# A decoder trunk of two layers: a fourth buffer for the indexer's rectified scores, and the last share of the down projection added by VectorE at the border of the layers

## The chip, the cores and the metric

The kernel runs on one core of one Trainium2 chip. The metric is the device time of one execution in microseconds (us). All arithmetic is float32; the large products are made of three products of a high and a low part each (wh, wl for the weights, xgh, xgl and the like for the activations), so that every weight block needs a split: ScalarE copies it rounded to wh, and VectorE or GpSimd (POOL in the profile) subtracts to get wl.

## The reference

```python
for l in range(DEPTH):                       # DEPTH = 2, SEQ = 512, D_MODEL = 1024
    h = rms_norm(x, attn_norm[l])
    x = x + token_mix(h, ...)                # GLA, DSA and MLA head groups, one w_in, one w_out
    h = rms_norm(x, mlp_norm[l])
    x = x + squared_relu_mlp(h, w_up[l], w_down[l])

# in the DSA head group of token_mix, per block of 128 queries:
    rel = relu(einsum('bqhd,bsd->bqhs', iq, ik))        # 8 indexer heads of 32
    score = einsum('bqhs,bqh->bqs', rel, iw)            # weighed and summed over the heads
    score = where(key_pos <= q_pos, score, NEG_INF)
    _, idx = top_k(score, 128)                          # the keys that the query attends to

def squared_relu_mlp(h, w_up, w_down):                  # D_FF = 4096
    return square(relu(h @ w_up)) @ w_down
```

## The kernel before

Activations lie transposed: x is 8 blocks of 128 features by 512 positions. The weights come as a stream of units of 128x1024, two buffers deep. In a layer units 0 to 23 are the input projection (UNITS: iq0, iq1, small, three of dv, cq = 6, ckv = 7, dq0 = 8, dq1 = 9, dk0, dk1, gq0, gq1, gk0, gk1 = 15, gg0 to gg3, four of gv), then 8 of the output projection, then four groups of 8 up and 8 down units. A unit is 24 matmuls of 512 columns on TensorE, three for each of 8 blocks k (L510 to L512 in the input projection, L889 to L891 in the MLP). The split of unit u+2 follows the end of unit u: ScalarE's copy at L944, then the low part, by VectorE at L1267, or by POOL at L458 for units 8 to 25 (POOL_LOW with AHEAD). Everything is ordered by hand, each engine running its own program in order and waiting on counting semaphores.

**The indexer.** It stands between units 5 and 9. There are 24 pairs i of a query block and a head (REL; 512 columns for i = 0 to 7, 384 for 8 to 15, 256 for 16 to 23), in six groups g of four. `relevance(g)` on TensorE (L644) makes four score blocks in banks 2 to 5, once all four are vacant; it stands midway in unit 6 (g = 0), behind unit 6 (1), midway in 7 (2), behind 7 (3), midway in 8 (4), and behind unit 8 and two statistics (5). `relevant(g)` on ScalarE (L1043) rectifies each into one of three buffers, rel[i % 3], after weighing i-3 has used that buffer, and frees the bank. `weighted(g)` on VectorE (L1393) adds it, times the head's weight, to the scores in sel. Below, relu i and weighing i are these. On ScalarE the relus of groups 3 and 4 stand around the gate's Exp and Ln, on VectorE weighings 16 to 19 stand behind both scans of the gate (L1470, L1472).

In each later unit u VectorE evacuates u (L1322 or its like), takes 2 to 4 steps of max and replace over the scores (L1342, L1346) and then does the norms and rotations of the heads: `mla_turn` (L1364, L1365), `mla_queries` (L1371, L1373), `dsa_queries` (L1354). After units 14 and 15 it is L1512 and `mla_keys` (L1379 to L1384), whose second operation, L1381, frees the bank of mk0 or mk1. TensorE's `mla_v` (L611) fills these banks again, ahead of units 16 and 17.

**The border of the layers.** In the last down group VectorE's `share` multiplies block d by rb (L1688) into rsb, POOL's `add_share` adds it to x (L476), ScalarE makes the high part of x for the next layer (L951) and its square (L957), VectorE the low part xgl (L1280) in `gained_low`, and POOL sums the squares in lnb (L437). Unit 0 of the next layer waits for xgl block by block.

Of the kernel before, what the change touches and what calls it, by code (L numbers as in the profile page):

```python
# [17 lines left out]
ALU = mybir.AluOpType  # L18
ACT = mybir.ActivationFunctionType

P = 128
T = 512
D = 1024
KB = D // P
# [6 lines left out]
GLA_H, GLA_DK, GLA_DV, RANK, TAU, CHUNK = 4, 64, 128, 16, 16.0, 64  # L31
H, DH = 4, 64
IDX_H, IDX_D = 8, 32
MIXED = [0, 1, 6, 7, 2, 3, 4, 5]
MIX_OF = [("gla", 0), ("gla", 1), ("out", 0), ("out", 1), ("gla", 2), ("gla", 3), ("out", 2), ("out", 3), ("out", 4)]
TOPK = min(256, T // 4)
# [15 lines left out]
GROUPS = D_FF // (8 * P)  # L52
# [153 lines left out]
def build_trunk(nc, x_in, stream, params, consts, out):  # L206
    with ExitStack() as ctx:
# [6 lines left out]
        def place(name, shape, dt=F32, at=None):  # L214
            words = int(np.prod(shape[1:]))
            off = cursor[0] if at is None else at
            if at is None:
                cursor[0] += (4 * words + 31) // 32 * 32
                assert cursor[0] <= base + 207 * 1024, (name, cursor[0] - base)
            t = nc.alloc_sbuf_tensor_at(name, list(shape), dt, offset=off)  # L220
            return t, off
# [29 lines left out]
        rel, _ = place("rel", [P, 3, T])  # L251
        st, _ = place("st", [P, NCHUNK, 2, GLA_DV], at=a0)
        sct, _ = place("sct", [P, 2, TB, P], at=a0 + 8192)
        gg, _ = place("gg", [P, GLA_H, T])
        sel, _ = place("sel", [P, SEL_AT[4]])
        dvt, _ = place("dvt", [P, TB, DVW])
        pb, pb0 = place("pb", [P, 2, T])
# [38 lines left out]
        def probs_t(j, n=T):  # L296

            return (ptb[:, 0, 0:n], ptb[:, 1, 0:n], pt2[:, 0:n], pt3[:, 0:n])[j % PLANES]

        def opening_square(k):  # L300

# [122 lines left out]
        @block.gpsimd  # L424
        def _(pool):
            pool.memset(ones[:], 1.0).then_inc(ones_ready.sem, 1)

            def sum_square(l, half, k):

                e = half * KB + k  # L430
                pool.wait_ge(*sq_ready.at(l, e))
                if k == 0:
                    alone(pool)
                    op = pool.tensor_copy(lnb[:], sqb[:, k % 2])
                else:
                    pool.wait_ge(*sq_summed.at(l, e - 1))
                    op = pool.tensor_tensor(lnb[:], lnb[:], sqb[:, k % 2], ALU.add)  # L437
                op.then_inc(sq_summed.sem, 1)

            pool.wait_ge(x_loaded[5], 16)  # L440
            pool.wait_ge(x_loaded[7], 16)
            pool.dma_start(con[:], consts).then_inc(const_loaded, 16)
            pool.dma_start(par[:, W_GATE:N_PAR], params[0][:, W_GATE:N_PAR]).then_inc(par_loaded, 16)
            for l in range(DEPTH):

                pool.wait_ge(*x_ready.at(l, -1))
                alone(pool)
                pool.memset(glrs[:], 0.0).then_inc(padded.sem, 1)
                pool.wait_ge(*padded.at(l, 0))
                alone(pool)  # L450
                pool.memset(cqn[QK:P, 1], 0.0).then_inc(padded.sem, 1)
                pool.wait_ge(*padded.at(l, 1))
                alone(pool)
                pool.memset(gqp[:], 0.0).then_inc(zeroed.sem, 1)
                pool.wait_ge(*lo_ready.at(l, POOL_LOW[0] + AHEAD - 1))
                for u in POOL_LOW:
                    pool.wait_ge(*hi_ready.at(l, u + AHEAD))
                    pool.tensor_tensor(wl[:, u % 2], raw[:, u % 2], wh[:, u % 2], ALU.subtract)\  # L458
                        .then_inc(lo_ready.sem, 1)
                    if u == 19:  # L460
                        pool.wait_ge(*B.filled(l, "mv1"))
                        alone(pool)
                    if u in (19, 21):
                        pool.memset(ke[:, (u - 19) // 2], 0.0).then_inc(zeroed.sem, 1)
                for k in range(KB):
                    sum_square(l, 1, k)

                final = l == DEPTH - 1
                if not final:
                    pool.wait_ge(*xl_ready.at(l, 2 * KB - 1))  # L470
                    pool.dma_start(par[:], params[l + 1]).then_inc(par_loaded, 16)

                def add_share(g, d):

                    pool.wait_ge(dn_freed[d % 2].sem, l * 16 + g * 4 + (d // 2 + 2))
                    pool.tensor_tensor(x[:, d], x[:, d], rsb[:, d % 2], ALU.add).then_inc(x_ready.sem, 1)  # L476

                with pool.Fori(0, GROUPS - 1) as g:
                    for d in range(KB):
                        add_share(g, d)  # L480
                for d in range(KB - final):
                    add_share(GROUPS - 1, d)
                    if d >= 1 and not final:
                        sum_square(l + 1, 0, d - 1)
                if not final:
                    sum_square(l + 1, 0, KB - 1)


        @block.tensor
# [445 lines left out]
        def _(act):  # L935
# [48 lines left out]
            for l in range(DEPTH):  # L984
# [51 lines left out]
                def relevant(g):  # L1036

                    for i in range(4 * g, 4 * g + 4):
                        n = (REL[i][0] + 1) * P
                        act.wait_ge(*B.filled(l, f"rel{i}"))  # L1040
                        if i >= 3:
                            act.wait_ge(*rel_used.at(l, i - 3))
                        act.activation(rel[:, i % 3, 0:n], B[f"rel{i}"][:, 0:n], ACT.Relu)\  # L1043
                            .then_inc(*B.on_read(f"rel{i}"))

                def tasks(u):
# [206 lines left out]
        def _(vec):  # L1253
# [10 lines left out]
            def low_part(s, hi_wait):  # L1264

                vec.wait_ge(*hi_wait)
                vec.tensor_tensor(wl[:, s], raw[:, s], wh[:, s], ALU.subtract).then_inc(lo_ready.sem, 1)  # L1267
# [9 lines left out]
            def gained_low(l, half, k, dst_h, dst_l, g):  # L1277

                vec.wait_ge(*xh_ready.at(l, half * KB + k))
                vec.scalar_tensor_tensor(dst_l[:, k], x[:, k], gain(g + k), dst_h[:, k],  # L1280
                                         ALU.mult, ALU.subtract).then_inc(xl_ready.sem, 1)

            vec.wait_ge(gains_loaded, 16)
            def sum_square(k):
                vec.wait_ge(*sq_ready.at(0, k))
                if k == 0:
                    op = vec.tensor_copy(lnb[:], opening_square(k))
                else:
                    vec.wait_ge(*sq_summed.at(0, k - 1))
                    op = vec.tensor_tensor(lnb[:], lnb[:], opening_square(k), ALU.add)  # L1290
                op.then_inc(sq_summed.sem, 1)
# [12 lines left out]
            for l in range(DEPTH):  # L1304
# [8 lines left out]
                def after(ins, sem, value):  # L1313

                    ins.then_inc(sem, 1)
                    vec.wait_ge(sem, value)
# [69 lines left out]
                def weighted(g):  # L1386

                    for i in range(4 * g, 4 * g + 4):
                        qb, h = REL[i]
                        n = (qb + 1) * P  # L1390
                        dst = scores_of(qb)
                        vec.wait_ge(*B.freed(l, f"rel{i}"))
                        after(vec.scalar_tensor_tensor(dst, rel[:, i % 3, 0:n], iws[:, qb - 1, h:h + 1],  # L1393
                                                       causal(qb) if h == 0 else dst, ALU.mult, ALU.add),
                              rel_used.sem, rel_used.at(l, i)[1])

# [286 lines left out]
                def share(g, p, s, lows=True):  # L1683

                    vec.wait_ge(dn_filled[s].sem, l * 16 + g * 4 + p + 1)

                    vec.wait_ge(x_ready.sem, l * 32 + g * 8 + p * 2 + (7 + s))
                    vec.tensor_tensor(rsb[:, s], B.t[s][:], rb[:], ALU.mult).then_inc(dn_freed[s].sem, 1)  # L1688
                    if lows:
                        low_part(s, (hi_ready.sem, l * N_UNIT + g * 16 + p * 2 + (N_IN + N_OUT + 8 + AHEAD + 1 + s)))  # L1690
# [20 lines left out]
                hidden_group(GROUPS - 1)  # L1711
                if l < DEPTH - 1:
                    vec.wait_ge(par_loaded, 16 * l + 32)
                    for d in range(KB):
                        share(GROUPS - 1, d // 2, d % 2)
                        if d >= 1:
                            gained_low(l + 1, 0, d - 1, xgh, xgl, G_ATTN)
                    gained_low(l + 1, 0, KB - 1, xgh, xgl, G_ATTN)
                else:
                    for d in range(KB):  # L1720
                        share(GROUPS - 1, d // 2, d % 2, lows=d < KB - AHEAD)
                    vec.wait_ge(*dn_freed[1].at(l, GROUPS * 4 - 1))
                    vec.tensor_tensor(x[:, KB - 1], x[:, KB - 1], rsb[:, 1], ALU.add).then_inc(last_added, 1)
# [119 lines left out]
```

## Time and profile before

| | |
|---|---|
| median of 3 runs | 1255.1 us (1255.06 to 1255.46) |
| the profiled execution | 1255.26 us, of it span 1253.5 us |
| TensorE (PE) busy | 1237.1 us, 99% of the span |
| VectorE (DVE) busy | 751.8 us, 60% |
| ScalarE (ACT) busy | 528.8 us, 42% |
| POOL busy | 217.1 us, 17% |
| chain that ended last | PE 92%, ACT 3%, DVE 3%, issue 1%, DMA 1% |
| granted TensorE clock | 0.9 or more of full speed in each of 40 slices |

Matmuls of TensorE are pipelined: one of 512 columns is shown with 0.39 us, and they start 0.227 us apart. A busy TensorE in the table thus says little of short waits; these are read from the starts. The second layer begins at about 628 us of the span. "Unit", "relu", "weighing" and "relevance" with a time below are those of the second layer.

### The profile page before, as it was taken

To read this page: it belongs to the slowest core of one execution; us is meant where nothing else is said; L and a number is where in the kernel's file an instruction comes from. 1 tells how busy PE (TensorE), PEld (TensorE's weight loads), DVE (VectorE), ACT (ScalarE), POOL (GpSimd) and SP (SyncE) were. 2 spreads that over 40 slices of the span, in tenths; PEclk is the share of its full clock that TensorE was granted. 3 is DMA by queue.
4 is the path that set the end of the run, shared out by engine and by line. 5 is a ranking of instruction groups with operands and counts; after the bars stand their busy time and mean duration, and the time that the engine had idled before them with its cause. 6 is when DMAs were issued, how large, how long until landed. Compare 5 with 4: busy or idle time off the path is not lost.

```text
span 1253.5 us, 17688 instructions
## 1 busy us (share of the span) xinstructions
PE 1237.1 (99%) x5956; PEld 973.9 (78%) x5956; DVE 751.8 (60%) x1233; ACT 528.8 (42%) x858; POOL 217.1 (17%) x141
## 2 busy tenths in 40 slices
PE   9999999999999999999999999999999999999998
PEld 7766876688888888888886668767888888888887
DVE  6689868644644554544756898685446445445444
ACT  5674438644223224224436643586432242232331
POOL 1122330020120110200621334200201102102002
PEclk9999999999999999999999999999999999999999
DMA  6212220033233223323222212201232223233223
GB/s 245 86 51 67 68 85 2 18 101 123 92 101 100 98 86 100 100 88 99 98 85 85 67 51 85 68 2 40 95 100 87 99 100 101 84 100 100 96 94 111
DMA packets 30720, 108.36 MB, mean 86 GB/s; under 512 B 3536, under 2 KB 3536, under 8 KB 30672
## 3 DMA queue, kind: packets, MB, share of 16 engines
q1 hardware_dynamic: 29520, 103.82, 24.9%
q0 software_dynamic: 432, 2.86, 0.6%
q10 hardware_dynamic: 720, 1.07, 0.3%
q8 instruction: 27, 0.44, 0.1%
q14 instruction: 21, 0.17, 0.0%
HBM read 105.64 MB, written 2.10 MB: 86 GB/s over the span
## 4 chain that ended last, share of the span: by engine, by line
PE 92%; ACT 3%; DVE 3%; issue 1%; DMA 1%; ACTq 0%; DVEq 0%
PE bank L889 19%; PE bank L890 19%; PE bank L891 19%; PE bank L510 6%; PE bank L512 6%; PE bank L511 6%; PE bank L533 2%; PE bank L532 2%; PE bank L531 2%; PE bank L546 2%; PE bank L772 2%; PE bank L784 1%; PE bank L799 1%; PE bank L750 1%; DMA x<-in_x 1%
## 5 line engine op out<-in xcount | busy, mean ns | idle before, releaser
L944 ACT ACTIVATE wh<-raw 128x1024 fp32r<-128x1024 f32 x191 | 201.6, 1055 | 382.7 <-PE bank L891 246.5
L1267 DVE TENSOR_TENSOR wl<-raw,wh 128x1024 fp32r<-128x1024 f32 x155 | 241.2, 1556 | 75.8 <-ACT wh L944 75.7
L889 PE MATMUL bank<-hh,wl 128*128 128x512 f32 x512 | 200.0, 391 | 0.0
L889 PE MATMUL bank<-xmh,wl 128*128 128x512 f32 x512 | 199.3, 389 | 0.0
L891 PE MATMUL bank<-hl,wh 128*128 128x512 f32 x512 | 199.2, 389 | 0.0
L890 PE MATMUL bank<-xmh,wh 128*128 128x512 f32 x512 | 199.2, 389 | 0.0
L891 PE MATMUL bank<-xml,wh 128*128 128x512 f32 x512 | 199.2, 389 | 0.0
L890 PE MATMUL bank<-hh,wh 128*128 128x512 f32 x512 | 199.2, 389 | 0.0
L476 POOL TENSOR_TENSOR x<-x,rsb 128x512 f32<-128x512 f32 x63 | 83.3, 1322 | 589.3 <-DVE rsb L1688 589.3
L510 PE MATMUL bank<-xgh,wl 128*128 128x512 f32 x368 | 151.3, 411 | 3.6 <-DVE xgl L1280 3.4
L1677 DVE TENSOR_TENSOR sqb<-tf 128x512 f32<-128x512 f32 x64 | 44.3, 692 | 181.6 <-ACT hh L1230 181.6
L512 PE MATMUL bank<-xgl,wh 128*128 128x512 f32 x368 | 143.5, 390 | 0.0
L511 PE MATMUL bank<-xgh,wh 128*128 128x512 f32 x368 | 143.5, 390 | 0.0
L458 POOL TENSOR_TENSOR wl<-raw,wh 128x1024 fp32r<-128x1024 f32 x36 | 86.0, 2389 | 235.1 <-ACT wh L944 235.1
L1228 ACT ACTIVATE tf<-bank 128x512 f32<-128x512 f32 x64 | 38.3, 598 | 203.3 <-PE bank L891 203.3
L1688 DVE TENSOR_TENSOR rsb<-bank,rb 128x512 f32<-128x512 f32 x64 | 44.3, 691 | 128.7 <-PE bank L891 126.5
L889 PEld LDWEIGHTS bank<-hh,wl 128*128 128x128 f32 x512 | 96.1, 188 | 20.4 <-issue 0.5
L889 PEld LDWEIGHTS bank<-xmh,wl 128*128 128x128 f32 x512 | 96.1, 188 | 20.4 <-DVE xml L1280 0.4
L890 PEld LDWEIGHTS bank<-hh,wh 128*128 128x128 f32 x512 | 96.1, 188 | 20.3 <-issue 0.5
L891 PEld LDWEIGHTS bank<-hl,wh 128*128 128x128 f32 x512 | 96.1, 188 | 20.1
L891 PEld LDWEIGHTS bank<-xml,wh 128*128 128x128 f32 x512 | 96.1, 188 | 20.0
L890 PEld LDWEIGHTS bank<-xmh,wh 128*128 128x128 f32 x512 | 96.1, 188 | 19.8
(215 smaller groups left out, 1641.5 us busy)
## 6 DMA issues: line engine op xcount, KB each, us to landing
raw<-in_stream SPq DMA_DIRECT2D x191, 512.0 KB, 3.3
out_y<-x SPq DMA_DIRECT2D x8, 256.0 KB, 3.6
x<-in_x ACTq DMA_DIRECT2D x4, 256.0 KB, 6.9
x<-in_x SPq DMA_DIRECT2D x4, 256.0 KB, 7.2
con<-in_consts POOLq DMA_DIRECT2D x1, 976.5 KB, 5.2
par<-in_params POOLq DMA_DIRECT2D x1, 916.0 KB, 5.0
par<-in_params POOLq DMA_DIRECT2D x1, 896.0 KB, 6.9
raw<-in_stream SPq DMA_DIRECT2D x2, 256.0 KB, 4.2
```

Of the source, the lines that this page charges most:

```text
L458: pool.tensor_tensor(wl[:, u % 2], raw[:, u % 2], wh[:, u % 2], ALU.subtract)\
L476: pool.tensor_tensor(x[:, d], x[:, d], rsb[:, d % 2], ALU.add).then_inc(x_ready.sem, 1)
L510: pe.matmul(bank[:], wk_l, act_h[:, k], start=(n == 0), stop=False)
L511: pe.matmul(bank[:], wk_h, act_h[:, k], start=False, stop=False)
L512: m = pe.matmul(bank[:], wk_h, act_l[:, k], start=False, stop=last)
L889: pe.matmul(B.t[s][:], wl[:, s, n_block(k)], src_h[:, k], start=(k == 0), stop=False)
L890: pe.matmul(B.t[s][:], wh[:, s, n_block(k)], src_h[:, k], start=False, stop=False)
L891: m = pe.matmul(B.t[s][:], wh[:, s, n_block(k)], src_l[:, k], start=False, stop=(k == KB - 1))
L944: act.activation(wh[:, s], raw[:, s], ACT.Copy).then_inc(hi_ready.sem, 1)
L1267: vec.tensor_tensor(wl[:, s], raw[:, s], wh[:, s], ALU.subtract).then_inc(lo_ready.sem, 1)
L1677: vec.tensor_tensor(sqb[:, s], tf[:, s], tf[:, s], ALU.mult).then_inc(hid_ready.sem, 1)
L1688: vec.tensor_tensor(rsb[:, s], B.t[s][:], rb[:], ALU.mult).then_inc(dn_freed[s].sem, 1)
```

## The change

The indexer has RELS = 4 buffers: three in rel and a fourth, rel_last, in the place of gg, which is first written at unit 16. Relu i waits for weighing i-4 and writes buffer i % 4.

At the border POOL leaves out its last add and sums squares 6 and 7 at the end. VectorE makes xgl 6 ahead of the last share, then the share, the add to x that POOL had, the low part of unit 1 of the next layer, and xgl 7. The add waits for POOL's adds before it (x_ready) and for its own share (down_freed1).

```diff
+RELS = 4
-        gg, _ = place("gg", [P, GLA_H, T])
+        gg, gg0 = place("gg", [P, GLA_H, T])
+        rel_last, _ = place("rel_last", [P, T], at=gg0)
+        def relu_of(i, n):
+
+            return rel[:, i % RELS, 0:n] if i % RELS < RELS - 1 else rel_last[:, 0:n]
...
-                for d in range(KB - final):
+                for d in range(KB - 1):
                     add_share(GROUPS - 1, d)
                     if d >= 1 and not final:
                         sum_square(l + 1, 0, d - 1)
                 if not final:
-                    sum_square(l + 1, 0, KB - 1)
+                    for d in (KB - 2, KB - 1):
+                        sum_square(l + 1, 0, d)
...
-                        if i >= 3:
-                            act.wait_ge(*rel_used.at(l, i - 3))
-                        act.activation(rel[:, i % 3, 0:n], B[f"rel{i}"][:, 0:n], ACT.Relu)\
+                        if i >= RELS:
+                            act.wait_ge(*rel_used.at(l, i - RELS))
+                        act.activation(relu_of(i, n), B[f"rel{i}"][:, 0:n], ACT.Relu)\
...
-                        after(vec.scalar_tensor_tensor(dst, rel[:, i % 3, 0:n], iws[:, qb - 1, h:h + 1],
+                        after(vec.scalar_tensor_tensor(dst, relu_of(i, n), iws[:, qb - 1, h:h + 1],
...
-                    for d in range(KB):
+                    for d in range(KB - 1):
                         share(GROUPS - 1, d // 2, d % 2)
                         if d >= 1:
                             gained_low(l + 1, 0, d - 1, xgh, xgl, G_ATTN)
+                    gained_low(l + 1, 0, KB - 2, xgh, xgl, G_ATTN)
+                    share(GROUPS - 1, 3, 1, lows=False)
+                    vec.wait_ge(*dn_freed[1].at(l, GROUPS * 4 - 1))
+                    vec.wait_ge(*x_ready.at(l + 1, -2))
+                    vec.tensor_tensor(x[:, KB - 1], x[:, KB - 1], rsb[:, 1], ALU.add).then_inc(x_ready.sem, 1)
+                    low_part(1, hi_ready.at(l + 1, 1))
                     gained_low(l + 1, 0, KB - 1, xgh, xgl, G_ATTN)
```

On VectorE, at the end of the first layer's last down group, before (rsb is a share, wl a low part of weights, xgl a low part of x):

```order
443 L1688 TENSOR_TENSOR rsb<-bank,rb 128x512
444 L1267 TENSOR_TENSOR wl<-raw,wh 128x1024
445 L1280 SCALAR_TENSOR_TENSOR xgl<-x,par,xgh 128x512
446 L1688 TENSOR_TENSOR rsb<-bank,rb 128x512
447 L1267 TENSOR_TENSOR wl<-raw,wh 128x1024
448 L1280 SCALAR_TENSOR_TENSOR xgl<-x,par,xgh 128x512 x2
449 L1267 TENSOR_TENSOR wl<-raw,wh 128x1024 x3
```

and now:

```order
449 L1695 TENSOR_TENSOR rsb<-bank,rb 128x512
450 L1274 TENSOR_TENSOR wl<-raw,wh 128x1024
451 L1287 SCALAR_TENSOR_TENSOR xgl<-x,par,xgh 128x512 x2
452 L1695 TENSOR_TENSOR rsb<-bank,rb 128x512
453 L1729 TENSOR_TENSOR x<-x,rsb 128x512
454 L1274 TENSOR_TENSOR wl<-raw,wh 128x1024
455 L1287 SCALAR_TENSOR_TENSOR xgl<-x,par,xgh 128x512
456 L1274 TENSOR_TENSOR wl<-raw,wh 128x1024 x3
```

The seventh xgl moved ahead of the last share, and the add to x stands between that share and the low part.

On POOL at the same place, before (x is an add of a share, lnb a sum of squares):

```order
42 L476 TENSOR_TENSOR x<-x,rsb 128x512
43 L437 TENSOR_TENSOR lnb<-lnb,sqb 128x512
44 L476 TENSOR_TENSOR x<-x,rsb 128x512
45 L437 TENSOR_TENSOR lnb<-lnb,sqb 128x512 x2
46 L448 MEMSET glrs 128x512
```

and now:

```order
42 L482 TENSOR_TENSOR x<-x,rsb 128x512
43 L443 TENSOR_TENSOR lnb<-lnb,sqb 128x512 x3
44 L454 MEMSET glrs 128x512
45 L457 MEMSET cqn 32x512
46 L460 MEMSET gqp 128x2048
```

The last add is gone, and three sums stand one behind the other. In the indexer no engine's order changes, only the buffer and what a relu waits for.

## Rows read from the trace of the kernel before

**Rows 1.** Waits of TensorE, whole span: who waited for whom, us in total, times, longest.
```profile
PE bank L644 <- ACT rel L1043: 4.1, 4, 1.5
PE bank L510 <- DVE xgl L1280: 3.4, 4, 1.0
```

**Rows 2.** Timeline of PE at the border: start us, us, what, idle before and releaser.
```profile
628.58 0.39 PE L510 MATMUL bank<-xgh,wl 128*128 128x512 f32 x1
...
632.44 0.39 PE L512 MATMUL bank<-xgl,wh 128*128 128x512 f32 x1
...
636.16 0.40 PE L510 MATMUL bank<-xgh,wl 128*128 128x512 f32 x1
```

**Rows 3.** Timelines of DVE, POOL and ACT at the border.
```profile
624.44 2.05 DVE L1267 TENSOR_TENSOR wl<-raw,wh 128x1024 fp32r<-128x1024 f32 x1 [0.40 <-ACT wh L944]
...
625.36 2.27 POOL L437 TENSOR_TENSOR lnb<-lnb,sqb 128x512 f32<-128x512 f32 x1
...
626.41 1.77 DVE L1280 SCALAR_TENSOR_TENSOR xgl<-x,par,xgh 128x512 fp32r<-128x512 f32 x1
...
630.80 3.96 POOL L437 TENSOR_TENSOR lnb<-lnb,sqb 128x512 f32<-128x512 f32 x2
...
630.88 0.73 ACT L951 ACTIVATE xgh<-x,par 128x512 fp32r<-128x512 f32 x1 [1.03 <-POOL x L476]
...
631.85 3.46 DVE L1280 SCALAR_TENSOR_TENSOR xgl<-x,par,xgh 128x512 fp32r<-128x512 f32 x2
```

**Rows 4.** Timelines in the indexer; the row of 669.90 is of the last chain.
```profile
668.99 2.40 POOL L458 TENSOR_TENSOR wl<-raw,wh 128x1024 fp32r<-128x1024 f32 x1 [31.12 <-ACT wh L944]
...
669.90 2.05 DVE sel L1393
...
672.77 0.93 PE L644 MATMUL bank<-ikr,iqT 32*128 32x384 f32 x8 [0.57 <-ACT rel L1043]
...
689.29 0.38 ACT L1043 ACTIVATE rel<-bank 128x256 f32<-128x256 f32 x1 [1.64 <-DVE sel L1393]
...
689.82 0.71 PE L644 MATMUL bank<-ikr,iqT 32*128 32x256 f32 x8 [1.45 <-ACT rel L1043]
...
690.70 2.42 POOL L458 TENSOR_TENSOR wl<-raw,wh 128x1024 fp32r<-128x1024 f32 x1 [10.52 <-ACT wh L944]
...
690.79 0.69 DVE L1322 TENSOR_TENSOR dqr<-bank,rb 128x512 f32<-128x512 f32 x1
...
696.32 1.10 PE L546 MATMUL bank<-sqb,con 128*128 128x512 f32 x2
```

**Rows 5.** Timelines of DVE and POOL behind the indexer, units 8 to 12.
```profile
693.97 0.75 DVE L1477 SCALAR_TENSOR_TENSOR cqn<-cqn,par,rsb 128x512 f32<-128x512 f32 x1 [2.49 <-ACT rsb L1021]
...
703.47 0.68 DVE L1364 TENSOR_TENSOR tf<-tf,con 32x512 f32<-32x512 f32 x1
...
705.77 2.36 POOL L458 TENSOR_TENSOR wl<-raw,wh 128x1024 fp32r<-128x1024 f32 x1 [5.19 <-ACT wh L944]
...
710.66 0.68 DVE L1371 TENSOR_TENSOR tf<-tf,qT 32x512 f32<-32x512 f32 x1
...
727.07 0.69 DVE L1371 TENSOR_TENSOR tf<-tf,qT 32x512 f32<-32x512 f32 x1
```

**Rows 6.** Timelines of POOL, DVE and PE around units 14 to 16.
```profile
744.85 0.74 DVE L1379 SCALAR_TENSOR_TENSOR kT<-bank,par,rsb 64x512 f32<-64x512 f32 x1 [0.77 <-ACT rsb L1035]
745.61 0.76 DVE L1381 SCALAR_TENSOR_TENSOR kT<-bank,par,rsb 64x512 f32<-64x512 f32 x1
...
748.93 2.39 POOL L458 TENSOR_TENSOR wl<-raw,wh 128x1024 fp32r<-128x1024 f32 x1 [5.66 <-ACT wh L944]
...
749.32 1.03 PE L611 MATMUL bank<-par,ckvn 128*128 128x256 f32 x4
...
753.37 0.76 DVE L1381 SCALAR_TENSOR_TENSOR kT<-bank,par,rsb 64x512 f32<-64x512 f32 x1
...
755.67 0.59 PE L611 MATMUL bank<-par,ckvn 128*128 128x256 f32 x2
```

## The prediction

> **What bounds the kernel now.** I read the waits of TensorE first, then the timelines of four engines at the places the change can reach. TensorE ends last almost everywhere: its list of waits is a few microseconds long, and two entries lead it, ScalarE's rectified scores (4.1 us in four waits) and VectorE's low parts of x (3.4 us in four) [rows 1]. The change goes at these two. The question is what is late next, so VectorE and POOL in the seventy microseconds behind the indexer matter as much as the waits themselves.
>
> **The lock between VectorE and GpSimd** decides both halves. At the border POOL's sum takes 2.27 us and VectorE's xgl 1.77 us [rows 3], where an operation of xgl's kind and size alone takes 0.75 (L1477 [rows 5]). They exclude one another and take turns: VectorE's low part of 624.44 ends at 626.49; POOL's sum can only then run and ends at 627.63, 1.2 us on; xgl, waiting since 626.41, ends 0.55 us behind that, at 628.18 [rows 3]. The same in the indexer: POOL's low part runs from 668.99 to 671.39, and a weighing from 669.90, which takes 2.05 us and so ends 0.56 us behind it [rows 4]. An instruction with a PSUM operand is not held: the evacuation of 690.79 takes 0.69 us under POOL's low part of 690.70 [rows 4]. Operations with two SBUF inputs on 32 or 96 partitions (L1364, L1371, L1373) never meet a POOL instruction in this trace. The cost of one that does lies between nothing and a full wait to POOL's end; I take the wait, since the nearest rows (weighing and xgl, also with two SBUF inputs) wait.
> The Trainium skill, page "SBUF — State Buffer", section "SBUF: two separate sides", says that the pair is an exclusive lock: a DVE instruction with two SBUF inputs and a GpSimd one that reads SBUF contend for it, and whoever starts first holds it for its whole instruction. The trace agrees (2.05 us for the weighing). By that rule the operations not seen here wait too, which speaks against this change; if they didn't, the time would be that of rival A.
>
> **The border.** Before: 18 matmuls run from 628.58 to 632.44, 0.227 us apart, so the seventh k should start at 632.67 and unit 1 at 632.44 + 7 x 0.227 = 634.03. It starts at 636.16 [rows 2]: the border costs 2.13 us. The cause is the order on VectorE: the last share, a low part, and only then xgl 6 and 7 from 631.85 for 3.46 us, in turn with POOL's two sums from 630.80 [rows 3].
> After, xgl 6 follows xgl 5 (628.18). POOL's sum 6 has no add ahead of it, waits since 627.6, goes first and ends at 629.4; xgl 6 ends at 629.4 + 0.55 = 629.95, well ahead of 632.67. The share, 0.69, ends at 630.6 and VectorE's own add (512 columns from SBUF, 0.68 as in L1371 [rows 5]) at 631.3, where POOL's ended at 630.8: x 7 is 0.5 later. ScalarE's copy (0.73 [rows 3]) ends at 632.05; it lies beside the low part of unit 1, some 1.2 us as POOL is idle, 631.3 to 632.5. xgl 7, 0.75, ends at 633.2; the square for POOL's last sum is there at 632.6, just too late to take the lock from it. TensorE wants xgl 7 at 633.35. So the wait goes: **gain 2.1 us**, by a margin of 0.15; if the sum comes first, xgl 7 is 1.2 late and the gain is 1.0. Unit 1's low part is due at 634.03. POOL's last sum ends no later than before, and its memsets behind it have no one waiting.
>
> **The fourth buffer, what it removes in each layer.** Relu i waits for weighing i-4 instead of i-3. Two waits matter. Relu 7 waited for weighing 4, held until 671.95; it now follows relu 6. Relevance 2, at 672.77 behind 0.57 us of idle time, starts about 0.7 sooner. Relu 19 waited 1.64 us, until 689.29, for weighing 16, which stands behind both scans on VectorE [rows 4]; it now follows relu 18, in a ScalarE chain that is itself 1.0 earlier (0.7 from TensorE, 0.3 from relu 15's wait). Relevance 5 stood idle 1.45 us, until 689.82; start to start that is 1.6, so it runs at 689.82 - 1.6 - 0.7 = 687.5, and relu 19 (686.6) is done by then. Another 0.3 goes at the statistic of 696.32 [rows 4], which stood behind a square on ScalarE. TensorE is then **2.6 us ahead**, and so are ScalarE's splits and POOL's low parts, which start 1.3 us behind a TensorE unit's end. No instruction is added on any queue.
>
> **What it brings up.** VectorE does not come along. Before, each POOL low part lay under an evacuation and the max and replace steps, whose single input is not held (705.77 + 2.36 = 708.1, and the first two-input operation is L1371 at 710.66 [rows 5]). Six such low parts follow, of which rows show the first and the last. VectorE's shift against before:
> - Unit 10: the low part starts at 690.70 - 2.7 = 688.0 and holds weighing 17 to 690.4; 17, 18, 19 (0.5 each) and the evacuation end at 692.6. L1477, which waited 2.49 us for ScalarE until 693.97 [rows 5], starts at 692.6: shift -1.4.
> - Unit 11, at 695.4, holds one of weighings 20 to 23 until 698.1: +2.0, shift +0.6.
> - Unit 12, 705.77 - 2.6 = 703.1 to 705.5: L1364, at 703.47 + 0.6 = 704.1, waits: +1.2, shift +1.8.
> - Unit 13, one unit of 8.9 us later, 712.1 to 714.4: L1371, at 710.66 + 1.8 = 712.5, waits: +1.7, shift +3.5.
> - Unit 14 likewise, +1.5, less 0.4 of small gaps. Unit 15, to 732.3: L1371 at 727.07 + 4.7 = 731.8 waits 0.4. Shift +5.0. Here it rests: the low part ends where the two-input work begins.
> - Another gap of 0.3 vanishes; unit 17 (748.93 - 2.6 = 746.3 to 748.7 [rows 6]) holds L1512 by 0.3 to 0.5; the idle 0.77 before L1379 vanishes [rows 6]. Shift at the keys **+4.3**.
> What hangs on it: TensorE's mla_v, whose bank L1381 frees. First pair: free at 745.61 + 0.76 = 746.37, used at 749.32, slack 2.95. Second: free at 753.37 + 0.76 = 754.13, used at 755.67, **slack 1.54** [rows 6]. The first now starts at 746.37 + 4.3 = 750.7 (+1.4), the second at 754.13 + 4.3 = 758.4, **+2.75 us** against before. For the gate units behind it VectorE has little work and TensorE is bound by itself, so the lateness stays. Layer 0 has the same timetable 620.9 us earlier, so twice 2.75 = 5.5.
>
> **The sum** is made against the profiled execution's 1255.26 us (span 1253.5 and 1.76 around it; the median of the runs is 1255.1): 1255.26 - 2.1 + 5.5 = **1258.6 us**.
>
> **Rivals.**
> A, VectorE keeps up: the operations on 32 and 96 partitions are not held, and its shift at L1381 stays under -1.1. Then 2.6 per layer is kept: 1255.26 - 2.1 - 5.2 = 1247.9. For it: the waits removed are real. Against: every two-input operation that met a POOL low part waited.
> B, in part: some holds miss and the shift is between -1 and +2. The layer changes by shift less 1.54, -2.5 to +0.5: some 1250 to 1254.
> C, worse: one more low part of 2.4 us in each layer falls into two-input work: 1261 to 1263. Nothing in the rows asks for it.
> D, the border gives 1.0 instead of 2.1: +1.1 on any of these.
> The forecast is itself the case on the slow side, one mechanism: POOL's low part, now early, in VectorE's two-input work. It decides at a shift of 1.54, where a layer turns from gain to loss.
>
> **How the numbers follow.** The forecast's case, with or without D, 55%: holds smaller or larger by 1 us per layer give 1256 to 1261. B 20%, A 18%, C 7%. A measurement tells about 0.2% from no change, 1252.6 to 1257.8. Of the forecast's case three in ten lie inside that, the rest above; with C slower 45%. Of B more than half lies below; with A faster 30%. Same 25%. The range for eight in ten is 1248.5 to 1261; the likeliest case alone has 1256 to 1261.
>
> **What would show it.** Border: no wait of L510's matmuls for xgl, unit 1 at 634.0 plus what layer 0 moved. Indexer: no wait of relevance for rel, and a weighing 17 of over 2 us. Then L1364 and L1371 with 1.3 to 2.4 us instead of 0.68 under POOL's low parts, and new waits of TensorE at mla_v for VectorE's kT, about 4 us at the first and 1.3 at the second in each layer. I am wrong if L1364 and L1371 keep 0.68 us while a low part runs (then A), and wrong in sign if the waits at mla_v sum to less than the 2.6 us gained ahead of them.

## The result, and the profile after

| | before | changed |
|---|---|---|
| median (lowest to highest) | 1255.29 us (1255.06 to 1257.28) | 1260.01 us (1259.35 to 1260.99) |
| changed / before | 1 | 1.0034 (95%: 1.0021 to 1.0047) |
| profiled execution, its span | 1255.26, 1253.5 us | 1260.79, 1259.0 us |
| granted TensorE clock, mean | 1.0 | 0.996 |

The changed kernel is 4.7 us slower. The prediction had said 3.3 us slower; 1260.0 lies in its range. The change as a whole is small, 0.34%, and outside the 95% interval of no change. Both waits that the change was aimed at are gone, and a larger one stands in their place. The lines of the kernel named before have moved down by 6 or 7 (L510 is now L517, L611 is L618, L644 is L651, L1364 is L1371, L1371 is L1378, L1381 is L1388).

**The waits.** The three largest waits of TensorE in the changed kernel (us in total, times, longest), which answer to [rows 1]:

```profile
PE bank L618 <- DVE kT L1388: 7.7, 2, 3.8
PE bank L791 <- DVE pb L1612: 1.7, 2, 0.9
PE bank L517 <- DVE xgl L1287: 1.5, 2, 0.8
```

Relevance no longer waits for a rectified score, and of the low parts of x only the two waits at the kernel's start are left (1.5 us of 3.4). New is mla_v, which waits for VectorE's kT once in each layer, 3.8 us each time.

**The border.** The timelines of PE, DVE and POOL, answering to [rows 2, 3]. Everything stands 4.48 us later than before, since layer 0 lost that much ahead of it.

```profile
633.06 0.39 PE L517 MATMUL bank<-xgh,wl 128*128 128x512 f32 x1
...
637.82 0.39 PE L517 MATMUL bank<-xgh,wl 128*128 128x512 f32 x1
638.50 0.39 PE L517 MATMUL bank<-xgh,wl 128*128 128x512 f32 x1
```

```profile
630.89 3.47 DVE L1287 SCALAR_TENSOR_TENSOR xgl<-x,par,xgh 128x512 fp32r<-128x512 f32 x2
...
635.00 0.69 DVE L1729 TENSOR_TENSOR x<-x,rsb 128x512 f32<-128x512 f32 x1
635.61 1.22 DVE L1274 TENSOR_TENSOR wl<-raw,wh 128x1024 fp32r<-128x1024 f32 x1
636.74 0.75 DVE L1287 SCALAR_TENSOR_TENSOR xgl<-x,par,xgh 128x512 fp32r<-128x512 f32 x1
...
637.05 1.59 POOL L443 TENSOR_TENSOR lnb<-lnb,sqb 128x512 f32<-128x512 f32 x1 [3.23 <-ACT sqb L964]
```

Unit 0 starts at 633.06 and unit 1 at 638.50, 5.44 us later, which is 24 matmuls 0.227 us apart. Before, it was 628.58 to 636.16, 7.58 us: 2.14 us are gained. The last xgl is done at 637.49, 0.33 ahead of its use at 637.82, and POOL's last sum came in behind it, not ahead of it: it is shown with 1.59 us and ends at 638.64, 1.15 behind the end of xgl. Less the 4.48, xgl 7 ends at 633.0 (forecast 633.2).

**Behind the indexer.** Timelines of PE, POOL and DVE in layer 1, answering to [rows 4 to 6]. Here 4.48 - 2.14, about 2.35 us, are to be taken off to compare with before.

```profile
689.96 0.71 PE L651 MATMUL bank<-ikr,iqT 32*128 32x256 f32 x8
690.32 2.52 POOL L464 TENSOR_TENSOR wl<-raw,wh 128x1024 fp32r<-128x1024 f32 x1 [8.48 <-ACT wh L951]
690.59 3.04 DVE L1400 SCALAR_TENSOR_TENSOR sel<-rel,iws,sel 128x256 f32<-128x256 f32 x2
...
694.80 0.74 DVE L1484 SCALAR_TENSOR_TENSOR cqn<-cqn,par,rsb 128x512 f32<-128x512 f32 x1
...
705.56 2.36 POOL L464 TENSOR_TENSOR wl<-raw,wh 128x1024 fp32r<-128x1024 f32 x1 [5.53 <-ACT wh L951]
706.06 2.41 DVE L1371 TENSOR_TENSOR tf<-tf,con 32x512 f32<-32x512 f32 x1
...
714.49 2.36 POOL L464 TENSOR_TENSOR wl<-raw,wh 128x1024 fp32r<-128x1024 f32 x1 [6.57 <-ACT wh L951]
714.97 2.42 DVE L1378 TENSOR_TENSOR tf<-tf,qT 32x512 f32<-32x512 f32 x1
...
724.10 2.22 DVE L1378 TENSOR_TENSOR tf<-tf,qT 32x512 f32<-32x512 f32 x1
...
734.45 0.81 DVE L1378 TENSOR_TENSOR tf<-tf,qT 32x512 f32<-32x512 f32 x1
...
752.30 0.76 DVE L1388 SCALAR_TENSOR_TENSOR kT<-bank,par,rsb 64x512 f32<-64x512 f32 x1
```

Relevance 5 starts without a wait. Then the 32-partition operations take 2.41, 2.42 and 2.22 us instead of 0.68, each lying over a low part of POOL's and ending half a microsecond behind it (705.56 + 2.36 = 707.92 and 706.06 + 2.41 = 708.47), until the fourth meets only the end of one (0.81).

**At mla_v.** The timeline of PE at all four places, both layers:

```profile
129.87 2.08 PE L618 MATMUL bank<-par,ckvn 128*128 128x256 f32 x4 [3.83 <-DVE kT L1388]
...
139.25 1.02 PE L618 MATMUL bank<-par,ckvn 128*128 128x256 f32 x4
...
753.12 1.40 PE L618 MATMUL bank<-par,ckvn 128*128 128x256 f32 x4 [3.84 <-DVE kT L1388]
...
761.18 1.02 PE L618 MATMUL bank<-par,ckvn 128*128 128x256 f32 x4
```

The first mla_v of a layer waits; the second, which was to wait 1.3 us, does not. Yet it is later than forecast. Against before (755.67 [rows 6], and in layer 0, 620.89 us earlier, 134.78) the second is 139.25 - 134.78 = 4.47 us late in layer 0 and 761.18 - 2.35 - 755.67 = 3.16 in layer 1. With the border: 4.47 - 2.14 + 3.16 = 5.5 us, and the span grew from 1253.5 to 1259.0. So the whole difference is at these three places.

What made the second late shows in the granted clock. Windows of the changed kernel, TensorE alone (stretch: its us, PE busy and matmuls, granted clock as a share of full, DMA share, GB/s):

```profile
126.00:129.00 3.00, 0.04 (x1) 1.00 0.04 4
129.00:130.00 1.00, 0.13 (x1) 0.60 0.84 233
130.00:136.00 6.00, 6.00 (x14) 0.50 0.13 49
136.00:137.00 1.00, 1.00 (x6) 0.99 0.00 0
749.00:753.00 4.00, 0.28 (x1) 1.00 0.18 50
753.00:754.00 1.00, 0.88 (x5) 0.92 0.81 320
754.00:757.00 3.00, 3.00 (x9) 0.50 0.00 1
757.00:758.00 1.00, 1.00 (x6) 0.87 0.00 0
```

TensorE comes out of the 3.8 us of idle time at half clock, or falls to it just behind (1.2 of 2.4 GHz), for over six microseconds in layer 0 and over three in layer 1. From the first mla_v to the second are 9.38 and 8.06 us, where before, at full clock and without a wait, it was 755.67 - 749.32 = 6.35 [rows 6]. The unit between them is then slower than VectorE's work, which frees the second bank at 760.82 in layer 1, so the second mla_v finds its bank free. The forecast had no such term.

### The profile page after: what moved, and what is told of

Read it like the earlier page. It is cut to its first block, busy times and chain, and to the rows that moved or that the text cites. A ratio compares the mean times of both kernels' runs of the same rounds, so it can differ in the third digit from the quotient of the medians.

```text
span 1259.0 us, 17687 instructions
## 1 busy us (share of the span) xinstructions
PE 1241.2 (99%) x5956; PEld 977.5 (78%) x5956; DVE 769.1 (61%) x1234; ACT 528.4 (42%) x858; POOL 215.3 (17%) x140
## 4 chain that ended last, share of the span: by engine, by line
PE 83%; DVE 10%; issue 4%; ACT 2%; DMA 1%; ACTq 0%; DVEq 0%
PE bank L896 18%; PE bank L898 18%; PE bank L897 18%; PE bank L517 4%; PE bank L518 4%; PE bank L519 4%; PE bank L540 2%; PE bank L539 2%; PE bank L538 2%; PE bank L779 1%; DVE sel L1400 1%; DVE sel L1353 1%; PE bank L791 1%; PE bank L806 1%; DVE tf L1378 1%
## 5 line engine op out<-in xcount | busy, mean ns | idle before, releaser
L517 PE MATMUL bank<-xgh,wl 128*128 128x512 f32 x368 | 152.9, 416 | 1.6 <-DVE xgl L1287 1.5
```

Of the source, the lines that this page charges most:

```text
L517: pe.matmul(bank[:], wk_l, act_h[:, k], start=(n == 0), stop=False)
```

## The experiments

All ran beside the kernel before, whose median was 1255.2 to 1255.4 us there.

**border_only: the border's part alone**, on the kernel before:

```diff
-                    for d in range(KB):
+                    for d in range(KB - 1):
                         share(GROUPS - 1, d // 2, d % 2)
...
+                    gained_low(l + 1, 0, KB - 2, xgh, xgl, G_ATTN)
+                    share(GROUPS - 1, 3, 1, lows=False)
...
```

> Only the border of the layers is changed; the indexer keeps three buffers. My theory: the 2.1 us that TensorE lost at the border go and nothing comes up behind them, 1253.2 us; no wait of TensorE for xgl at the border, no wait at mla_v. Rival (VectorE's add makes block 7 later and the sums collide with xgl): gain of 1.0 or less, 1254.3 or more.

Measured: 1252.94 us (1252.72 to 1253.24), ratio 0.9979 (0.9969 to 0.9988). The border gives 2.2 us against the 1255.2 beside it, as worked out from the one row where unit 1 was late. Of TensorE's waits, relevance's is whole again, and that of the low parts is only at the start:

```profile
PE bank L645 <- ACT rel L1044: 4.1, 4, 1.5
PE bank L511 <- DVE xgl L1281: 2.2, 2, 1.2
```

**fourth_only: the fourth buffer alone**, the changed kernel with the lines above undone:

> Only the fourth buffer; the border is as before. My theory: all of the loss is the fourth buffer's, +4.5 us in the first layer and +3.2 in the second as the profile of the changed kernel shows, 1262.9 us, with TensorE's wait at mla_v of 3.8 us in each layer and a halved clock behind it. Rival (the border part costs time, or the two parts act on one another): about 1260.

Measured: 1263.46 us (1261.79 to 1265.4), ratio 1.0063 (1.0045 to 1.008), with the wait at mla_v as in the changed kernel (7.7 us in two). The loss is all the fourth buffer's. It is 3.4 us above the changed kernel by medians and 2.6 by the spans of the profiled executions (1261.6, 1259.0), where the border alone gave 2.2; executions of this kernel are 3.6 us apart, so the medians don't tell the two apart. The traces account for the rest. Here the clock stands at half for over six microseconds in both layers:

```profile
129.00:135.00 6.00, 4.93 (x12) 0.50 0.28 90
754.00:760.00 6.00, 5.04 (x12) 0.50 0.26 87
```

From the first mla_v to the second it takes 8.95 and 8.85 us, 17.80 in all, against 9.38 + 8.06 = 17.44 in the changed kernel: 0.4 of the 2.6. And the one execution of this kernel with a mean clock of 0.997 took 1261.79 us, where the three of the changed kernel with that clock took 1259.35 to 1259.52: 2.3 to 2.4 apart.

**pool_after: POOL's low parts held back**, the changed kernel with one wait more:

```diff
                     pool.wait_ge(*hi_ready.at(l, u + AHEAD))
+                    if 8 <= u <= 15:
+                        pool.wait_ge(*B.freed(l, UNITS[u]))
                     pool.tensor_tensor(wl[:, u % 2], raw[:, u % 2], wh[:, u % 2], ALU.subtract)\
```

> The changed kernel, but POOL starts the low part that follows units 8 to 15 only when VectorE has evacuated that unit, so that it lies under the max and replace steps again. Same work, one wait more on POOL. My theory (POOL's early low part holds VectorE's two-input work): L1371 and L1378 back to 0.68 us, no wait at mla_v, 2.6 us gained per layer and 2.1 at the border, 1247.9 to 1249 us. Rival 1 (VectorE has too much work in this stretch whatever POOL does): waits at mla_v stay above 2 us, 1257 or more. Rival 2 (the relus that run ahead cost by themselves): 1257 or more.

Measured: 1248.03 us (1247.92 to 1248.21), ratio 0.9939 (0.9922 to 0.9955). A wait added to POOL takes 12 us off the changed kernel, and no other run is faster. The timelines of DVE, POOL and PE in layer 1:

```profile
697.53 0.68 DVE L1373 TENSOR_TENSOR tf<-tf,con 32x512 f32<-32x512 f32 x1
...
700.41 1.47 DVE L1351 MAX8 m<-sel 128x8 f32<-128x384 f32 x3
...
700.64 2.41 POOL L466 TENSOR_TENSOR wl<-raw,wh 128x1024 fp32r<-128x1024 f32 x1 [5.05 <-DVE dkn L1331]
...
704.72 0.68 DVE L1380 TENSOR_TENSOR tf<-tf,qT 32x512 f32<-32x512 f32 x1
...
742.21 1.03 PE L620 MATMUL bank<-par,ckvn 128*128 128x256 f32 x4
```

POOL now waits for VectorE's evacuation (dkn) and works under the max and replace steps behind it, which have a single input: the three max steps of 700.41 lie over its low part of 700.64 and take the same 1.47 us as in the kernel before. The 32-partition operations are back at 0.68 us, and no mla_v waits. This also shows the cause of the 2.4 us: they are the same operations on the same data, with POOL's instruction moved away. And 1248.0 is rival A's price, 1247.9, so the gain of 2.6 us per layer was real and was given back behind it.

**three_pool: the same wait without the fourth buffer**, on border_only:

> Border changed, three buffers, and POOL waits for VectorE's evacuation of units 8 to 15. My theory: with three buffers POOL's low parts were where they should be, so the wait alone gives nothing, 1252.7 to 1253.2 us, as with the border alone (1252.9); the gain of POOL's wait exists only together with the fourth buffer. Rival (POOL's wait is a gain by itself, and the fourth buffer is worth less than 5 us): under 1252.

Measured: 1253.15 us (1253.01 to 1253.41), ratio 0.9979 (0.9969 to 0.9989), against 1252.94 without the wait. Holding POOL back is worth nothing by itself. It pays only where the fourth buffer has brought POOL early, so the 12 us are what the holds and the half clock behind them cost, and not something that the kernel before paid too.

**relu19_late and relu7_late: one old wait put back** into the changed kernel. In the first, only the last relu of the long chain waits as before (with 7 in place of 19 in the second):

```diff
-                            act.wait_ge(*rel_used.at(l, i - RELS))
+                            act.wait_ge(*rel_used.at(l, i - (3 if i == 19 else RELS)))
```

> The changed kernel, but relu 19 still waits for weighing 16, so that only the early wait (relu 7) and relu 15's go. My theory: ScalarE's chain, POOL's low parts and VectorE's work all move up by the same 1.0 us, nothing meets that did not meet before; TensorE gains 1.0 per layer, no wait at mla_v: 1255.2 - 2.2 - 2.0 = 1251.0 us. Rival (any move of the indexer against VectorE costs, or the fourth buffer as such): 1255 or more.

Measured: 1251.19 us (1251.03 to 1251.4), ratio 0.9961 (0.9947 to 0.9975). A wait of TensorE that was removed is put back, and the kernel is 8.8 us faster. TensorE's list has it, second behind the waits at the kernel's start:

```profile
PE bank L651 <- ACT rel_last L1050: 2.3, 2, 1.2
```

and mla_v is no longer in it: the 32-partition operations take 0.68 us, since POOL's low parts are 1.6 us later again.

> The changed kernel, but relu 7 still waits for weighing 4; relu 19 is free. My theory: TensorE and POOL's low parts are 1.9 us ahead behind the indexer instead of 2.6, and VectorE comes to rest at the end of POOL's low parts, which are now 0.7 later; so mla_v is later still than in the changed kernel, by 0.5 to 1 us per layer: 1261 to 1262.5 us, although a wait less is removed. Rival (the loss grows with what is gained ahead): less loss than the changed kernel, 1257 to 1259.

Measured: 1261.97 us (1261.09 to 1262.93), ratio 1.0046 (1.003 to 1.0063). Here the wait that comes back is small (0.6 us), too little to move POOL's low parts out of the 32-partition operations, so the layer pays both. Waits and timelines of DVE and PE:

```profile
PE bank L618 <- DVE kT L1388: 7.7, 2, 3.8
PE bank L651 <- ACT rel_last L1050: 1.2, 2, 0.6
```

```profile
707.22 2.42 DVE L1371 TENSOR_TENSOR tf<-tf,con 32x512 f32<-32x512 f32 x1
...
754.29 2.01 PE L618 MATMUL bank<-par,ckvn 128*128 128x256 f32 x4 [3.83 <-DVE kT L1388]
```

The two together show that what decides is the moment at which POOL's low parts come: by the prediction's terms TensorE is 2.6 - 1.6 = 1.0 us ahead in the first and 2.6 - 0.7 = 1.9 in the second; the one loses nothing behind the indexer, the other all of its lead and more.

**filled and half_filled: TensorE kept busy in its wait.** The same matmuls of an unused product, 14 and 6 of them, ahead of the first mla_v of each layer, into a bank that is overwritten afterwards:

```diff
                 mla_k_stat(1)
+                weights_ready(l, 16)
+                pe.wait_ge(*B.vacant(l, "gg0"))
+                for n in range(14):
+                    pe.matmul(B["gg0"][:], wh[:, 0, n_block(n % KB)], xgh[:, n % KB], start=True, stop=True)
                 mla_v(0)
```

> The changed kernel, but TensorE runs 14 matmuls into the free bank of unit 16 ahead of mla_v(0), where it stood idle; their result is overwritten. My theory (the idle time of 3.8 us makes the clock fall to half for the matmuls behind it): granted clock 1.0 throughout, unit 16 at 5.4 us, a second wait of about 1.3 us at mla_v(1) instead, +2.75 us per layer: 1258.7 us. Rival (the clock falls for another reason): clock 0.5 behind mla_v all the same, 1260 us.

Measured: 1259.11 us (1258.84 to 1259.28), ratio 1.0027 (1.0017 to 1.0038): 28 matmuls added, and 0.9 us less than the changed kernel, whose lowest execution is 1259.35. Timeline and windows of PE:

```profile
130.08 1.13 PE L618 MATMUL bank<-par,ckvn 128*128 128x256 f32 x4 [0.71 <-DVE kT L1392]
...
137.83 1.13 PE L618 MATMUL bank<-par,ckvn 128*128 128x256 f32 x4 [1.15 <-DVE kT L1392]
```

```profile
130.00:134.00 4.00, 3.92 (x17) 1.00 0.24 92
```

The clock stays whole, the first mla_v still waits for VectorE, and now the second does as well, 1.15 us; that is the forecast's wait of 1.3. From the first to the second are 7.75 us, where the forecast had 758.4 - 750.7 = 7.7. Layer 1 has the same (1.15 and 7.75). The changed kernel has 9.38 in layer 0 and 8.06 in layer 1: the half clock costs 1.6 and 0.3 us there.

> As with 14 matmuls ahead of mla_v(0), but with 6, so that TensorE stands idle some 2.5 us there instead of 3.8 (none) and 0.7 (14). Where the clock falls after 3.8 us and not after 1.45 us, this place lies between. My theory says only that the loss by the clock comes from idle time: either clock 1.0 and the time of the run with 14, 1259.1 us, or a fall that is shorter or as long as without, 1259.1 to 1260.0. Against it: a clock that falls more than in the changed kernel.

Measured: 1259.23 us (1258.91 to 1260.72), ratio 1.0031 (1.0019 to 1.0043). Timeline, and windows as before:

```profile
129.83 1.87 PE L618 MATMUL bank<-par,ckvn 128*128 128x256 f32 x4 [2.51 <-DVE kT L1392]
...
137.88 1.02 PE L618 MATMUL bank<-par,ckvn 128*128 128x256 f32 x4
```

```profile
126.00:130.00 4.00, 1.49 (x7) 1.00 0.25 70
130.00:134.00 4.00, 4.00 (x11) 0.57 0.18 66
```

With 2.5 us of idle time the clock falls too, for over three microseconds in each layer, and what it costs mostly lies where the second wait would have been (7.75 us with it, 8.05 here, 7.87 in layer 1). A fallen clock costs only what it adds beyond the next wait. Two other executions of this kernel have a mean clock of 0.999, as high as undisturbed ones of the kernel before, so behind 2.5 us of idle time the clock seems not to fall in every execution; there is no trace of those two.

**mlav_later: more slack instead of less delay**, the changed kernel with mla_v moved one unit back:

```diff
-                mla_v(0)
                 unit(16)
-                mla_v(1)
+                mla_v(0)
                 unit(17)
+                mla_v(1)
```

> The changed kernel, but TensorE runs each mla_v one unit later (behind units 16 and 17). The holds of VectorE by POOL stay, only the first operation that ran into them has 6 us more. My theory (the loss is the slack at mla_v, nothing else): no wait there, clock 1.0, L1371 and L1378 still 2.4 us; the 2.6 per layer come through less 0.5 at unit 18, whose bank VectorE frees late: 1248 to 1249.5 us. Rival (VectorE's lateness is passed on at other places all the same): 1253 or more.

Measured: 1252.17 us (1252.04 to 1253.79), ratio 0.997 (0.9957 to 0.9982). This missed, by some 3 us. The wait at mla_v is gone, but not the lateness of VectorE, and units 17 and 18 themselves need banks that it frees. Timeline of PE:

```profile
752.62 0.47 PE L517 MATMUL bank<-xgh,wl 128*128 128x512 f32 x1 [0.44 <-DVE kinv L1462]
...
760.41 0.47 PE L517 MATMUL bank<-xgh,wl 128*128 128x512 f32 x1 [1.00 <-DVE gg L1329]
```

That is 1.44 us of idle time per layer. From the first mla_v to the end of unit 18 it takes 14.8 us where the next run takes 12.7, so 2.1 are lost, and twice that is what separates the two.

The profiled execution took 1253.79 us and the other five 1252.04 to 1252.25. Its clock stands at half for over three microseconds at the very start of the first layer, where TensorE had waited 0.99 and then 1.76 us for the low parts of x:

```profile
12.00:15.00 3.00, 3.00 (x8) 0.50 0.61 189
```

Executions of the kernel before that are some 1.5 us above the rest have a mean clock of 0.998, as this one does.

**both: mla_v later and POOL held back:**

> POOL waits for VectorE's evacuation and mla_v stands one unit later. My theory: each alone removes the loss, so together they give no more than the better one: 1247.9 to 1248.2 us.

Measured: 1248.16 us (1247.92 to 1248.29), ratio 0.9935 (0.9919 to 0.9952). With VectorE in time, where mla_v stands makes no difference (1248.03 without). So the 4.0 us between mlav_later and this run are the holds', through the two waits above.

## Why the prediction was right, and where it was short

**The border: right.** Forecast 2.1, 2.14 in the trace, 2.2 as a run of its own. The doubt whether POOL's sum takes the lock first (rival D) was settled by the rows: xgl 7 went first.

**The lead of TensorE: right.** Relevance 5 at 687.61 on before's clock, forecast 687.5.

**The holds: right, nearly one by one.** A hold is what an operation of VectorE's takes longer under an instruction of POOL's. Start times less 2.35 us, against the forecast: L1484 (L1477 before) 692.45 for 692.6; L1371 703.71 for 704.1; L1378 712.62, 721.75 and 732.10 for 712.5, 721.6 (718.05 in the trace before, and the shift of 3.5) and 731.8; the bank free at 750.71 for 750.7; the first mla_v at 750.77 for 750.7. What rows of before didn't show, whether a 32-partition operation is held, was decided for the wait, and it waits. The rule of the Trainium skill (page "SBUF — State Buffer", section "SBUF: two separate sides") makes no exception for few partitions, and the trace agrees: 2.41 us for 0.68. pool_after shows the cause by moving POOL's instruction, relu19_late by moving everything, and three_pool shows that POOL's wait by itself gives nothing.

**The size: short by 1.7 us in layer 0 and by 0.4 in layer 1.** The step that failed is the last term of the sum, "+2.75 us" at the second mla_v. VectorE's part of it was as forecast (in filled, the one with the clock kept whole, the second waits 1.15 us, and the interval is 7.75). Missing was what TensorE's 3.8 us of idle time do to its own clock: it came back at half and made the unit between the two mla_v longer than VectorE's work, 9.38 and 8.06 us instead of 7.75, with the wait at the second covered by it. The runs show 4.47 and 3.16 instead of 2.75, in the profiled execution; the median is 0.8 below that execution and 0.9 above filled, so the half clock costs on average less than there: the three executions at a mean clock of 0.997 are only 0.2 to 0.4 above filled. How the length of the half clock comes to differ, with the same idle time ahead of it, is not settled by these runs; it isn't a matter of the layer, since it is over six microseconds in both layers of fourth_only and over three in both of half_filled.

**"Wrong in sign if the waits at mla_v sum to less than the 2.6 us gained ahead of them"**: they sum to 3.83 per layer, in one wait. The shift of 1.54 at which a layer turns from gain to loss was not tested, as no run has a shift near it; two runs only lie on either side. With TensorE 1.0 us ahead (relu19_late) the layer keeps its gain: (1252.94 - 1251.19) / 2 = 0.9 us per layer, nearly all of it. At 1.9 ahead (relu7_late) it loses more than with the change itself.

**The rivals.** A would have been 1247.9, and is what pool_after makes (1248.03). B and C didn't occur: no hold was missing or added. B's price was worked out wrong at its lower end: 1255.26 - 2.1 and twice -2.5 to +0.5 are 1248.2 to 1254.2, not 1250 to 1254.

**The expectation that failed, mlav_later**, had counted the slack of mla_v alone. The banks of gg and kinv, one unit further on, had a slack that was smaller than VectorE's 4.3 us. A deadline that is moved back uncovers the next one on the same late engine; the way out was to take away the lateness.

## What to carry to other kernels

When a wait is removed ahead of a stretch, write down which engines come earlier by it and which don't, and look at what those that come early will meet: here POOL moved by 2.6 us into VectorE's two-input work, and holds of 1.5 to 2.0 us each turned TensorE's 2.6 us of lead into 4.3 us of lateness at VectorE. A wait of the helping engine for the right moment (POOL behind VectorE's evacuation, under its single-input max and replace steps) is then worth more than the removed wait: 1248.0 us against 1260.0 and 1255.3. And a wait of several microseconds on TensorE is to be priced with what its clock does behind it, less what the following wait would have cost anyway.

## What the runs showed of the hardware

- A VectorE operation with two SBUF inputs on 32 partitions is held as one on 128 is: L1371, 0.68 us alone, 2.41 under POOL's low part of 2.36 us, ending 0.55 us behind it.
- The granted clock stayed whole behind TensorE idle times of 0.71, 1.00, 1.15 (filled, mlav_later) and 1.45 us [rows 4], and fell around those of 2.51 (0.57 over four microseconds) and 3.83 us (0.50, 1.2 GHz). The length of one idle time doesn't settle it: the clock also fell 1.3 us behind the end of one of 1.76 us at the start of mlav_later, and stayed whole around one of 1.99 us at the start of filled. The fall behind 3.83 us lasted over six microseconds in one place and over three in another of the same execution, with TensorE busy all the while. The Trainium skill, page "TensorE: Matmul & The Clock Gate", section "Part 1: The HAM clock gate", also has the idle array at 1.2 of its 2.4 GHz, and the trace agrees: 0.50 in the windows above.
- What the half clock costs depends on what is late next and on how much of it lies behind the end of the wait: in the changed kernel 1.6 us for over six microseconds of it and 0.3 for over three; in fourth_only, where it began 1.5 and 1.75 us ahead of the end of the wait, 1.2 and 1.1 us for over six.
